# Attention scores written to PSUM as 384 and 256 keys instead of 512 and 128

## What was changed

The five key tiles of a head are cut between banks in another way: three tiles (384 columns) in one bank and two (256 columns) in the shared middle bank, where it was four (512) and one (128). The first head now ends and the second begins without a gap, so both lie in one run of 1280 columns, where the second began 896 columns behind the first. The second head's keys come as tiles 3, context, 0, 1, 2. The two instructions that combine a differential pair on VectorE are cut at 384 and 256 columns accordingly. The number of instructions stays.

```diff
-KEYS = [[0, 1, 2, 3, TT], [TT, 0, 1, 2, 3]]
+KEYS = [[0, 1, 2, 3, TT], [3, TT, 0, 1, 2]]
...
-        return bass.AP(flat_set.tensor, flat_set.offset, [list(flat_set.ap[0]), [896, 2], [1, T]])
+        return bass.AP(flat_set.tensor, flat_set.offset + P, [list(flat_set.ap[0]), [T, 2], [1, T]])
...
-                    nc.tensor.matmul(m.ps[:, b + 1, 0:P], m.rq[low, qb, pos, :], m.kv[low, kb[0], TT, :],
-                                     start=True, stop=True).then_inc(m.sem("tail_scored"), 1)
-                    nc.tensor.matmul(m.ps[:, b + 2, :], m.rq[high, qb, pos, :],
-                                     m.kv[high, kb[1], 0:4, :].rearrange("p t c -> p (t c)"), start=True, stop=True)
-                    nc.tensor.matmul(m.ps[:, b, :], m.rq[low, qb, pos, :],
-                                     m.kv[low, kb[0], 0:4, :].rearrange("p t c -> p (t c)"), start=True, stop=True)
+                    nc.tensor.matmul(m.ps[:, b + 1, 0:2 * P].rearrange("p (t c) -> p t c", c=P), m.rq[low, qb, pos, :],
+                                     m.kv[low, kb[0], 3:TT + 1:2, :], start=True, stop=True).then_inc(m.sem("tail_scored"), 1)
+                    nc.tensor.matmul(m.ps[:, b + 2, 0:3 * P], m.rq[high, qb, pos, :],
+                                     m.kv[high, kb[1], 0:3, :].rearrange("p t c -> p (t c)"), start=True, stop=True)
+                    nc.tensor.matmul(m.ps[:, b, P:512], m.rq[low, qb, pos, :],
+                                     m.kv[low, kb[0], 0:3, :].rearrange("p t c -> p (t c)"), start=True, stop=True)
                     pe.wait_ge(m.sem("tail_scored"), sum(x[1] < CTX for x in steps[:s + 1]))
-                    last = nc.tensor.matmul(m.ps[:, b + 1, 384:512], m.rq[high, qb, pos, :], m.kv[high, kb[1], TT, :],
-                                            start=True, stop=True)
+                    last = nc.tensor.matmul(m.ps[:, b + 1, 2 * P:512].rearrange("p (t c) -> p t c", c=P), m.rq[high, qb, pos, :],
+                                            m.kv[high, kb[1], 3:TT + 1:2, :], start=True, stop=True)
...
-                    tail_, main = slice(T, T + P), slice(T + P, 2 * T)
-                    nc.vector.scalar_tensor_tensor(out=e[:, 0:512], in0=e[:, main], scalar=a[:, 6:7], in1=e[:, 0:512],
+                    main, tail_ = slice(T + 2 * P, 2 * T), slice(T, T + 2 * P)
+                    nc.vector.scalar_tensor_tensor(out=e[:, 0:3 * P], in0=e[:, main], scalar=a[:, 6:7], in1=e[:, 0:3 * P],
                                                    op0=ALU.mult, op1=ALU.add)
-                    nc.vector.scalar_tensor_tensor(out=e[:, 512:T], in0=e[:, tail_], scalar=a[:, 6:7], in1=e[:, 512:T],
+                    nc.vector.scalar_tensor_tensor(out=e[:, 3 * P:T], in0=e[:, tail_], scalar=a[:, 6:7], in1=e[:, 3 * P:T],
                                                    op0=ALU.mult, op1=ALU.add).then_inc(m.sem("e_ready"), 1)
```

## The computation

```
def gqa_block(q, k, v):
    s = jnp.einsum('bqkgd,bskd->bkgqs', q, k).astype(jnp.float32) * (HEAD_DIM ** -0.5)
    p = jax.nn.softmax(s, axis=-1).astype(v.dtype)
    return jnp.einsum('bkgqs,bskd->bqkgd', p, v)

def diff_block(q, k, v, lam):
    s = jnp.einsum('bqhmd,bshmd->bhmqs', q, k).astype(jnp.float32) * (HEAD_DIM ** -0.5)
    p = jax.nn.softmax(s, axis=-1)
    p = p[:, :, 0] - lam * p[:, :, 1]
    return jnp.einsum('bhqs,bshe->bqhe', p.astype(v.dtype), v)
```

## Baseline

| | |
|---|---|
| median of three runs | 2427.85 us (2427.55 to 2431.57) |
| the profiled execution's own time | 2426.91 us |
| span of the profiled execution | 2425.1 us |
| TensorE matmul busy | 2338.1 us, 96% of the span |
| VectorE busy | 1505.5 us, 62% |
| ScalarE busy | 1077.1 us, 44% |
| maximum over both heads (L1438, VectorE) | 64 times, 1487 ns each |
| 1575 to 1652 us, attention of the second layer (77.00 us) | TensorE 71.76, VectorE 63.25, ScalarE 57.40 busy; TensorE's granted clock 1.00 |

### Profiler output for the unedited kernel

One profiled execution on the slowest core, in us unless ns is written; L12 is line 12 of the kernel. 1 busy time (PEld: TensorE's weight loads), 2 busy tenths in 40 slices (PEclk: granted clock), 3 DMA queues, 4 the chain that ended last, 5 costly groups with the idle time before them and its releaser, 6 DMA issues. The chain is left out here.

```text
span 2425.1 us, 40917 instructions
## 1 busy us (share of the span) xinstructions
PE 2338.1 (96%) x16479; PEld 2161.9 (89%) x16479; DVE 1505.5 (62%) x2400; ACT 1077.1 (44%) x2129; POOL 216.0 (9%) x176
## 2 busy tenths in 40 slices
PE   7999989899999999999999899898999999999999
PEld 6877867799999899999997787677999989999998
DVE  5345557776664864856653564686776568567473
ACT  5533356744442542533335243675444335335252
POOL 1430000100003100000135200000000040000000
PEclk8999999999999999999999999999999999999999
DMA  9324243032235122331331151302222432313222
GB/s 275 114 67 151 91 130 114 1 96 79 79 114 156 53 87 70 88 105 54 98 129 53 50 186 58 102 1 62 73 80 66 154 108 70 103 54 105 56 80 83
DMA packets 246698, 224.03 MB, mean 92 GB/s; under 512 B 6976, under 2 KB 232336, under 8 KB 246000
## 3 DMA queue, kind: packets, MB, share of 16 engines
q1 hardware_dynamic: 242528, 219.25, 29.1%
q0 software_dynamic: 512, 0.66, 0.3%
q10 hardware_dynamic: 3472, 1.52, 0.2%
HBM read 211.70 MB, written 9.70 MB: 91 GB/s over the span
## 5 line engine op out<-in xcount | busy, mean ns | idle before, releaser
L2334 ACT ACTIVATE ring_high<-raw 128x512 fp32r<-128x512 f32 (+1 forms) x278 | 158.4, 610 | 251.6 <-PE ps L2693 145.7
L2478 DVE TENSOR_TENSOR ring_low<-raw,ring_high 128x512 fp32r<-128x512 f32 (+1 forms) x278 | 204.6, 761 | 74.6 <-ACT ring_high L2334 70.5
L2766 PE MATMUL ps<-hH,ring_low 128*128 128x320 f32 x640 | 197.9, 309 | 0.3
L2766 PE MATMUL ps<-hH,ring_high 128*128 128x320 f32 x640 | 197.8, 309 | 0.0
L2766 PE MATMUL ps<-hL,ring_high 128*128 128x320 f32 x640 | 197.8, 309 | 0.0
L359 PE MATMUL ps<-wH,hL 128*128 128x512 f32 (+1 forms) x460 | 179.0, 389 | 9.3 <-DVE wL L873 6.4
L1538 DVE SCALAR_TENSOR_TENSOR xT<-ps,mod,xT 128x512 f32<-128x512 f32 (+1 forms) x128 | 64.0, 545 | 188.6 <-PE ps L2693 188.6
L359 PE MATMUL ps<-wH,hH 128*128 128x512 f32 (+1 forms) x460 | 172.0, 374 | 0.0
L2693 PE MATMUL ps<-gH,ring_low 128*128 128x320 f32 x704 | 160.8, 310 | 0.3 <-DVE xT L1538 0.3
L2693 PE MATMUL ps<-gH,ring_high 128*128 128x320 f32 x704 | 160.4, 309 | 0.0
L2693 PE MATMUL ps<-gL,ring_high 128*128 128x320 f32 x704 | 160.4, 309 | 0.0
(11 more groups left out here) (385 smaller groups left out, 6275.4 us busy)
## 6 DMA issues: line engine op xcount, KB each, us to landing
raw<-in_w_in SPq DMA_DIRECT2D x56, 1024.0 KB, 5.4
raw<-in_w_ffn_in SPq DMA_DIRECT2D x88, 512.0 KB, 5.2
gmod<-in_w_mod SPq DMA_DIRECT2D x16, 1024.0 KB, 5.5
modw<-in_w_mod SPq DMA_DIRECT2D x16, 1024.0 KB, 5.3
raw<-in_w_ffn_out SPq DMA_DIRECT2D x16, 1024.0 KB, 5.3
b_raw<-in_w_branch SPq DMA_DIRECT2D x22, 512.0 KB, 4.2
head_w<-in_w_mod SPq DMA_DIRECT2D x8, 1024.0 KB, 12.3
raw<-in_w_out SPq DMA_DIRECT2D x8, 1024.0 KB, 6.1
```

The lines of the kernel that those rows point to most:

```text
L2334: nc.scalar.activation(ring_block(m.ring_high, b, src.shape[1], src.shape[2]), src, ACT.Copy).then_inc(m.sem("w_high"), 1)
L2478: nc.vector.tensor_tensor(ring_block(m.ring_low, b, nk, cols), src, ring_block(m.ring_high, b, nk, cols).bitcast(F32), ALU.subtract).then_ ...
L2766: last = nc.tensor.matmul(m.ps[:, plan.banks[n, 0][BANK[what]], 0:HALF], w[:, k, :], a[:, k, :], start=(first and k == 0 and q == 0), stop ...
```

## Expected

TensorE was taken to pace attention: 0.16 to 0.21 us saved a step, times 64 steps, is 10.2 to 13.7 us; about 85% of 12 us, 10 us, gave 2417.5 us, range 2412.5 to 2423.5.

## On the chip

New time over old: 1.0017, so close to no change.

| | before | after |
|---|---|---|
| median, 13 runs each | 2427.85 us (2426.70 to 2431.57) | 2432.93 us (2430.54 to 2435.67) |
| span of the profiled execution | 2425.1 us | 2433.9 us |
| TensorE matmul busy | 2338.1 us | 2346.9 us |
| VectorE busy | 1505.5 us | 1506.3 us |
| ScalarE busy | 1077.1 us | 1075.8 us |

The kernel became slower: the ratio to before is 1.0017, 95% interval 1.001 to 1.0024, or 2.4 to 5.8 us (4.1 us by the ratio, 5.1 by the two medians). VectorE and ScalarE do what they did: the maximum over 1280 columns takes 1487 ns as before, the exponential 0.79 us, and the two combining instructions 619 and 479 ns in place of 752 and 347. TensorE was busy 8.8 us longer.

The account below looks back on a forecast made before the run.

Parts of the forecast that it names:

- The path: Attention: TensorE sets the pace, busy 71.76 of 77 us in the second layer; a shorter score block shortens each step.
- the ring of scores, transposes, copy, exponential: Attention, second layer: scores, transposes, ScalarE's copy, second exponential, next scores; 3.58 us, with the scores in it in full.
- The price of a pass: Score matmuls: 512 columns 0.22 us, 128 columns about 0.115 us, set by weights, leaving room for about 256 columns free.
- the gain of 10 to 14 us: Attention's score passes: 0.16 to 0.21 us saved a step, times 64 steps 10.2 to 13.7 us.
- The comparison that led there: 128-column passes in attention: about 0.115 us behind 128-column weights, 0.054 us behind 64-column weights, so weights set the price.
- The way to the other side: 256-column passes pay weights, then columns (four times 0.054 us); two-piece reads 0.08 us a step; about 2433 us; slower 0.03.

## Afterwards

### Why the prediction was wrong

The forecast was 2417.5 us, 10 us faster, with a range of 2412.5 to 2423.5. The change made the kernel slower, 2427.85 to 2432.93 us (ratio 1.0017, interval 1.001 to 1.0024).

**The main cause.** Both heads put their 256 columns into one bank, and the second head's matmul waits until the first head's is done. At 256 columns that one ends so late that the weights of the waiting matmul are no longer loaded while the second head's 384 columns run. They are loaded in the open, and the score block, from a step's first score matmul to its first transpose, grows from 1.28 to 1.38 us. With 64 blocks that is 6.4 us; the traces show 5.7 us from the first to the last scores of the two layers, and the medians 5.1. With the new cut for the first head alone the kernel took 2427.00 us, for the second head alone 2427.49, against 2427.61 for the kernel before beside them, no difference beyond the noise: with either cut alone the load still lies under the second head's long matmul. With the wait of the kernel before made later and nothing else changed, the block grew by 0.32 us and the kernel by 20.8 us. In every trace the load of those weights starts 0.05 to 0.06 us behind the end of the pass that is waited for, so it is the wait that sets it.

**The path: right.** The prediction said that TensorE paces attention and that the score block stands in the ring of scores, transposes, copy, exponential in full. The kernel before with that wait made later bears this out: 0.32 us times 64 is 20.5 us, and 20.8 were measured. That ring took 3.58 us before and 3.67 after.

**The price of a pass: the step that failed.** The prediction held that a 128-column score pass pays for its weights, not its columns, so that 128 columns could be moved into it at no cost, for a gain of 0.16 to 0.21 us a step. It took the 0.22 us between the starts of two long passes as the price of 512 columns. But those passes belonged to two heads, which run side by side on the two halves of the array's rows. The passes of one head came 0.44 us apart with 512 columns, 0.32 with 384 and 0.22 with 256 (with only the second head cut anew): about 0.86 ns a column (0.44 us over 512). At that rate 128 columns take 0.11 us, which is what was read as the price of weights. So no pass had free room. Each head has 640 columns in two passes, 1.10 us, before and after, and the gain of 10 to 14 us never existed. The two kernels with one head cut anew show it most plainly: half of the move is made there and no load is opened, and the blocks still take 1.28 and 1.27 us.

**The comparison that led there** misled in the same way. The prediction set a 128-column pass behind 128-column weights (0.115 us) against one in the product with the values, behind 64-column weights (0.054 us), and took the difference for the price of the weights. But consecutive passes of that product write two different halves of the output partitions, and they run in pairs: in the trace of the kernel before, the 20 records of the row at 339.87 us start 0.007 us apart within a pair and, behind the first pair, 0.109 from pair to pair. Each half thus pays about 0.11 us for 128 columns, with weights half as wide too, and that is what the columns alone cost at the rate above.

**The way to the other side: the right time for a wrong reason.** The prediction named 2433 us as the slower case, from weights and columns paid one after the other in all four short passes and from keys read in two pieces. With keys in one piece the kernel took 2435.33 us and its block 1.38, so the two-piece reads are not the loss. A 256-column pass whose weights came ahead cost 0.22 us, its columns alone. Only one weight load a step came newly into the open, the one behind the wait, and that it adds up to nearly the time named is a coincidence. The prediction did not look at that wait at all, though the program shows it between the third and the fourth matmul.

**What stays open.** The profiled span after was 8.8 us longer, not 5.1. About 2.6 us of it lie behind attention, 1.3 in each layer, where the granted clock was lower in that execution (0.66 against 0.87 of full speed from 480 to 490 us; the two levels are 1.2 and 2.4 GHz, so the stretch was partly at the lower one). In both executions TensorE had been idle for 3.43 us just before. What the change has to do with that was not tried; the kernels with one head cut anew, no slower than before, also took 1.4 to 1.5 us longer than the kernel before from the last scores of the second layer to the merge. A kernel with both cuts but without the shared bank and its wait was not tried either.

### What to carry to other kernels

Where matmuls alternate between two parts of the array, read the price of a pass between two starts in the same part; the distance to the next row of the timeline is then only about half of it. A wait between two matmuls still decides whether the second one's weights are loaded ahead, even where the timeline shows no idle time behind it: lengthening what it waits for and shortening what covers the load cost nothing here one by one, and 5.1 us together. Compare the start of the weight load with the start of its matmul; where they coincide behind a wait, the load is in the open.

### What the runs showed of the hardware

A load of weights of 64 rows by 128 columns that is not hidden cost 0.10 us (the next pass came 0.32 us after the first in place of 0.22). The Trainium skill, TensorE: Matmul & The Clock Gate, LDWEIGHTS (loading the stationary operand), puts a load at its number of columns over 1.2 in ns, which makes an estimate of 107 ns for 128; the 0.10 us that lay open agree, while the profile's record of one load is 0.18 to 0.19 us long.

Weights were loaded while the same rows of the array were busy: with only the second head cut anew, the load for that head's last matmul started at 343.21 us, while its 384-column pass held the same 64 rows from 343.10 until the next pass began at 343.42, and that next pass was not lengthened (0.22 us to the one behind it). The same page of the Trainium skill, The mechanism, says in its list of what overlaps that a weight load overlaps with running matmuls only when their row groups differ, although the paragraph ahead of that list also lets a load into a background weight buffer go ahead. This run shows an overlap on the same rows, so the "only" does not hold here, and the measurement decides.
